# Means over the sample's cached pages: made in the attention stage by TensorE, or in the branch projection by VectorE

**Profile.** How to read it: one execution, slowest core, us unless ns; L and a number is a source line. 1 busy time by engine, 2 the same in 40 slices (tenths; PEclk the granted TensorE clock), 3 DMA queues, 4 the chain that set the end, 5 groups by cost and what they waited for, 6 DMA issues and landing times. The chain is left out here.

```text
span 2930.5 us, 31474 instructions
## 1 busy us (share of the span) xinstructions
PE 2104.9 (72%) x10991; PEld 1333.9 (46%) x10991; DVE 1498.4 (51%) x3579; ACT 613.1 (21%) x1798; POOL 1499.0 (51%) x1509
## 2 busy tenths in 40 slices
PE   8999988985967889957899956754267776653054
PEld 6788854674645567633354633321244442110010
DVE  4421033056989965256621478777666664015700
ACT  4331045023433210024521122311011010000000
POOL 1210000034445676556554677767657676546865
PEclk9999989987978999968899977866589887877567
DMA  5224452454763899988799979989989999999898
GB/s 183 87 82 142 139 199 104 165 172 165 272 204 123 323 399 375 373 323 295 283 379 375 336 253 391 412 304 354 367 322 392 364 366 350 403 383 359 315 373 304
DMA packets 209779, 843.31 MB, mean 288 GB/s; under 512 B 25752, under 2 KB 32728, under 8 KB 190104
## 3 DMA queue, kind: packets, MB, share of 16 engines
q0 software_dynamic: 170912, 644.95, 59.0%
q1 hardware_dynamic: 38712, 196.36, 18.2%
HBM read 821.80 MB, written 23.54 MB: 288 GB/s over the span
## 5 line engine op out<-in xcount | busy, mean ns | idle before, releaser
L3322 POOL DMA_INDIRECT e_ring<-in_peer_u,e_idx x576 | 669.4, 1162 | 423.2 <-DVE e_dot L3478 233.4
L3322 POOL DMA_INDIRECT e_ring<-in_peer_v,e_idxT x576 | 613.8, 1066 | 348.2 <-issue 162.0
L3478 DVE CUSTOM_DVE_ANT_0 e_ring<-e_ring,e_h 128x1024 f32<-128x1024 f32 x576 | 707.3, 1263 | 120.8 <-DMA e_ring<-in_peer_u,e_idx 53.2
L3389 PE MATMUL ps<-e_ring,e_wz 128*32 128x512 f32 x2304 | 361.6, 749 | 321.1 <-DMA e_ring<-in_peer_v,e_idxT 271.2
L3389 PEld LDWEIGHTS ps<-e_ring,e_wz 128*32 128x32 f32 x2304 | 76.8, 126 | 531.7 <-issue 513.4
L362 PE MATMUL ps<-hTb,wb 128*128 128x320 f32 x384 | 111.9, 447 | 0.0
L1685 POOL CAST ra_atf<-ra_at 128x32 f32<-128x32 uint32 x8 | 1.7, 212 | 173.8 <-DVE ra_hit L1678 173.8
L362 PEld LDWEIGHTS ps<-hTb,wb 128*128 128x128 f32 x384 | 73.8, 197 | 29.5 <-issue 3.8
L3521 DVE TENSOR_TENSOR e_x<-e_x,ps 128x512 f32<-128x512 f32 x10 | 6.4, 684 | 147.7 <-PE ps L3389 105.8
L1084 POOL MEMSET inda<- 128x256 f32 x1 | 0.3, 312 | 150.7 <-POOLq L3771 150.7
L641 POOL TENSOR_TENSOR sa_xdt<-xnata,dt 128x512 f32<-128x512 f32 x8 | 8.3, 1042 | 114.4 <-ACT mTa L504 98.1
(11 more groups left out here) (728 smaller groups left out, 4365.6 us busy)
## 6 DMA issues: line engine op xcount, KB each, us to landing
wb<-in_weights SPq DMA_DIRECT2D x63, 1024.0 KB, 4.9
e_ring<-in_weights SPq DMA_DIRECT2D x36, 1024.0 KB, 4.9
wb<-in_late_weights SPq DMA_DIRECT2D x6, 2048.0 KB, 9.2
room<-in_late_weights SPq DMA_DIRECT2D x6, 2048.0 KB, 15.0
h<-in_weights SPq DMA_DIRECT2D x11, 1024.0 KB
xs<-in_weights SPq DMA_DIRECT2D x10, 1024.0 KB
e_ring<-in_peer_u,e_idx POOLq DMA_INDIRECT x576
e_ring<-in_peer_v,e_idxT POOLq DMA_INDIRECT x576
```

Of the source, the lines that this page charges most:

```text
L3322: nc.gpsimd.indirect_dma_start(out=self.ring[:, self.slot(place), :], out_offset=None, in_=k.peer_u if kind == "u" else k.peer_v, in_offse ...
L3389: last = nc.tensor.matmul(k.ps[32 * b:32 * b + 32, self.SUMS + i, :], self.wz[:, at:at + 32], self.ring[:, self.slot(self.v_at[n]), 512 * ...
L3478: v.tensor_tensor_reduce(uu, uu, self.h[:, tile % 2, :], 1.0, 0.0, ALU.mult, ALU.add, self.dot[:, tile % 2, t:t + 1]).then_inc(self.dotted, 1)
```

**Timings so far.**

- time, median of 3 (lowest to highest): 2935.74 us (2935.3 to 2948.03)
- the profiled execution: time, span: 2932.19 us, 2930.5 us
- granted TensorE clock, mean over the span: 0.842
- PE, DVE, ACT, POOL busy: 72%, 51%, 21%, 51%
- HBM traffic over the span: 288 GB/s

**Computes.**

```python
past_cmp = pool_cmp[page_table].reshape(b, past // CMP_BLOCK, CMP_BLOCK, KV_HEADS, 2, ATTN_HEAD_DIM).mean(axis=2)
```

**Change tried.** The page work leaves the attention and its compressed stage (where the first two gathers were issued) and goes into the first half's branch `ba`. All gathers are issued there. VectorE adds up the 16 rows of a partition in one reduction a page (output 128x256, read as 16 values at a distance of 1 KB each), ahead of its share of a block; one matmul a page then takes the means over four partitions, ScalarE copies them out, and one DMA stores all eight pages at the stage's end instead of eight DMAs. The intermediate tiles lie in tiles that are idle in the first half.

```diff
--- before.py
+++ after.py
@@ -961,6 +961,7 @@
         k.w.enter(PAIRS * per, lambda i: (gated, 2 * (i // per) + 2) if i % per == 0 else
                   (projected, 2 * (i // per) + 2 if per == 2 else 2 * (i // per) + i % per))
         zgate = None if which else k.zgate_done
+        pages = Pages(nc, k, ctx) if g.first and not which else None
 
         @block.sync
         def _(sp):
@@ -970,11 +971,16 @@
                 k.w.feed(sp, k.w.first_in(3))
                 sp.wait_ge(x_kept, 16)
             k.w.feed(sp)
+            if pages:
+                pages.store(sp)
 
         @block.gpsimd
         def _(pool):
             for i in range(2 * KD):
                 ex.pool(i)
+            if pages:
+                for b in range(NB):
+                    pages.pool(b)
 
         @block.tensor
         def _(pe):
@@ -1013,6 +1019,12 @@
                 project(2 * n)
                 ex.pe(4 * n + 3)
                 project(2 * n + 1)
+                if pages and n:
+                    pages.pe(2 * n - 2)
+                    pages.pe(2 * n - 1)
+            if pages:
+                pages.pe(KD - 2)
+                pages.pe(KD - 1)
 
         @block.scalar
         def _(act):
@@ -1029,6 +1041,11 @@
                 if i:
                     ex.act(4 * n + 2)
                     ex.act(4 * n + 3)
+                if pages and m >= 4:
+                    pages.act(m - 4)
+            if pages:
+                for b in range(KD - 4, KD):
+                    pages.act(b)
 
         @block.vector
         def _(dve):
@@ -1040,6 +1057,8 @@
                     ex.dve(4 * n)
                     ex.dve(4 * n + 1)
                 ex.dve(4 * n + 2 + i)
+                if pages:
+                    pages.dve(m)
                 dve.wait_ge(sigmoids, m + 1)
                 if not which:
                     own(v.tensor_tensor(sig[:, m % 2, :], sig[:, m % 2, :], k.yr[:], ALU.mult))
@@ -1249,9 +1268,6 @@
         @block.gpsimd
         def _(pool):
             nc.gpsimd.memset(both[:], 0.0).then_inc(zeroed, 1)
-            if g.first:
-                for b in range(2):
-                    gather_pages(nc, k, k.cache_cmp_kv, b, k.page_room[b], k.page_ahead[b])
             for i in range(HOOKS):
                 ex.pool(i)
 
@@ -1391,15 +1407,7 @@
         ex = k.ex
         ex.plan(N, k.share["attn_prompt"])
         k.w.enter(0)
-        if g.first:
-            pages = Pages(nc, k, ctx)
-            assert N == NB * pages.STEPS
         block = ctx.enter_context(nc.Block(no_gpsimd_drain=True))
-
-        @block.sync
-        def _(sp):
-            if g.first:
-                pages.store(sp)
 
         def weights(u):
 
@@ -1415,8 +1423,6 @@
         def _(pool):
             for i in range(N):
                 ex.pool(i)
-                if g.first:
-                    pages.pool(i)
 
         @block.tensor
         def _(pe):
@@ -1474,8 +1480,6 @@
                     value((i - 3) // 2)
                 if i < N:
                     ex.pe(i)
-                    if g.first:
-                        pages.pe(i)
 
         def copy(eng, d, side, done):
             n = width(d)
@@ -1486,8 +1490,6 @@
             for i in range(N + 1):
                 if i < N:
                     ex.act(i)
-                    if g.first:
-                        pages.act(i)
                     n = width(i)
                     act.wait_ge(maxed, i + 1)
                     for u in (2 * i, 2 * i + 1):
@@ -1505,8 +1507,6 @@
                     for u in (2 * i, 2 * i + 1):
                         nc.scalar.activation(weights(u)[:, 0:n], weights(u)[:, 0:n], ACT.Copy,
                                              scale=wgt[:, u:u + 1]).then_inc(scaled, 1)
-            if g.first:
-                pages.copy(NB - 1)
 
         @block.vector
         def _(dve):
@@ -1544,8 +1544,6 @@
                     add((i - 6) // 4)
                 if i < N:
                     ex.dve(i)
-                    if g.first:
-                        pages.dve(i)
                     give(i)
             add(N // 4 - 1)
             dve.wait_ge(added, N // 4)
@@ -2262,99 +2260,64 @@
 
 
 
-    STEPS = 4
-
     def __init__(self, nc, k, ctx):
         self.nc, self.k = nc, k
-        sb = lambda n, s: ctx.enter_context(nc.sbuf_tensor("pg_" + n, s, F32))
         sem = lambda n: ctx.enter_context(nc.semaphore("pg_" + n))
-        self.ind, self.fold = sb("ind", [P, NCMP_S]), sb("fold", [P, NCMP_S])
-        self.part, self.mean = sb("part", [P, 2, KVW]), sb("mean", [NCMP_S, 2, 2, P])
-        self.ind_set, self.ind_done, self.own_s, self.folded, self.averaged, self.parted, self.summed, self.copied = (
-            sem(n) for n in ("ind_set", "ind_done", "own", "folded", "averaged", "parted", "summed", "copied"))
-        self.stored = [sem(f"stored{i}") for i in range(2)]
-
-    def pool(self, i):
+        self.part = k.ex.x1[:, 0:2 * KVW].rearrange("p (a c) -> p a c", a=2)
+        self.ind = k.ex.x1[:, 2 * KVW:2 * KVW + NCMP_S]
+        self.mean = k.xs[0:NCMP_S, :].rearrange("p (b c d) -> p b c d", b=NB, c=2)
+        self.ind_set, self.ind_done, self.reduced, self.summed, self.copied, self.stored = (
+            sem(n) for n in ("ind_set", "ind_done", "reduced", "summed", "copied", "stored"))
+
+    def pool(self, b):
         nc, k, pool, N = self.nc, self.k, self.nc.gpsimd, NCMP_S
-        b, step = divmod(i, self.STEPS)
-        if i == 0:
+        if b == 0:
+            for i in range(2):
+                gather_pages(nc, k, k.cache_cmp_kv, i, k.page_room[i], k.page_ahead[i])
             own = Link(pool, self.ind_set)
-            ind = self.ind[:]
+            ind = self.ind
             own(pool.memset(ind, 1.0 / CMP))
             own(pool.affine_select(out=ind, in_=ind, compare_op=ALU.is_ge, fill=0.0, base=0,
                                    pattern=[[-CMP // RUN, N]], channel_multiplier=1))
             pool.affine_select(out=ind, in_=ind, compare_op=ALU.is_ge, fill=0.0, base=CMP // RUN - 1,
                                pattern=[[CMP // RUN, N]], channel_multiplier=-1).then_inc(self.ind_done, 1)
-        if step == 2 and b + 2 < NB:
-            pool.wait_ge(self.averaged, b + 1)
+        if b + 2 < NB:
+            pool.wait_ge(self.reduced, b + 1)
             gather_pages(nc, k, k.cache_cmp_kv, b + 2, k.page_room[b % 2], k.page_ahead[b % 2])
 
-    def dve(self, i):
-        if i == 0:
-            v, k, fold, N = self.nc.vector, self.k, self.fold[:], NCMP_S
-            own = Link(v, self.own_s)
-            own(v.tensor_tensor(fold, k.ident[:, 0:N], k.ident[:, N:2 * N], ALU.add))
-            own(v.tensor_tensor(fold, fold, k.ident[:, 2 * N:3 * N], ALU.add))
-            v.tensor_tensor(fold, fold, k.ident[:, 3 * N:4 * N], ALU.add).then_inc(self.folded, 1)
-
-    def sums(self, b):
-
-        return self.k.ps[:, 6 + b % 2, 0:KVW]
+    def dve(self, b):
+        dve, v, k = self.nc.vector, self.nc.vector, self.k
+        dve.wait_ge(k.page_ahead[b % 2], 16 * (b // 2 + 1))
+        if b >= 2:
+            dve.wait_ge(self.summed, b - 1)
+        v.tensor_reduce(self.part[:, b % 2, :], k.page_room[b % 2].rearrange("p (r c) -> p c r", c=KVW), AX.X,
+                        ALU.add).then_inc(self.reduced, 1)
 
     def means(self, b):
-        return self.k.ps[0:NCMP_S, 4, KVW * (b % 2):KVW * (b % 2) + KVW]
-
-    def pe(self, i):
-        nc, k, pe, N = self.nc, self.k, self.nc.tensor, NCMP_S
-        b, step = divmod(i, self.STEPS)
-        if i == 0:
+        return self.k.ps[0:NCMP_S, 6 + b % 2, 0:KVW]
+
+    def pe(self, b):
+        nc, pe = self.nc, self.nc.tensor
+        if b == 0:
             pe.wait_ge(self.ind_done, 1)
-        if step < 2:
-            if step == 0:
-                pe.wait_ge(k.page_ahead[b % 2], 16 * (b // 2 + 1))
-                if b >= 2:
-                    pe.wait_ge(self.parted, b - 1)
-            for r in range(8 * step, 8 * step + 8):
-                c = N * (r % 4)
-                last = nc.tensor.matmul(self.sums(b)[c:c + N], self.ind[:], k.page_room[b % 2][:, KVW * r:KVW * r + KVW],
-                                        start=(r < 4), stop=(r >= RUN - 4), skip_group_check=True)
-            if step == 1:
-                last.then_inc(self.averaged, 1)
-        if step == 3:
-            pe.wait_ge(self.parted, b + 1)
-            if b == 0:
-                pe.wait_ge(self.folded, 1)
-            if b >= 2:
-                pe.wait_ge(self.copied, b - 1)
-            nc.tensor.matmul(self.means(b), self.fold[:], self.part[:, b % 2, :], start=True,
-                             stop=True).then_inc(self.summed, 1)
-
-    def act(self, i):
-        act, a = self.nc.scalar, self.nc.scalar
-        b, step = divmod(i, self.STEPS)
-        if step == 2:
-            act.wait_ge(self.averaged, b + 1)
-            if b >= 2:
-                act.wait_ge(self.summed, b - 1)
-            a.copy(self.part[:, b % 2, :], self.sums(b)).then_inc(self.parted, 1)
```

(24 more changed lines are left out.)

**Predicted.** The prediction took TensorE and a chain of engines in turn to bound the attention, and TensorE the branch projection. 2936 - 11 (attention) + 7 (lag and tail) = 2932 us; predicted 2933, range 2924 to 2951.

**Outcome.** Run time went up by 1.2%.

| | kernel before | changed kernel |
|---|---|---|
| median | 2936.03 us (10 runs, 2924.61 to 2955.69) | 2972.64 us (10 runs, 2964.6 to 2986.53) |
| ratio | 1 | 1.0124, 95% interval 1.0096 to 1.0153 |
| profiled execution: time, span | 2932.19, 2930.5 us | 2985.9, 2984.2 us |

The change makes the kernel slower by 1.24%, 28 to 45 us by the interval. One statement made ahead of the result has to be put right first: the page work does not go into `ba`, the branch projection behind the attention. The condition in the diff is `g.first and not which`, and `which` is 0 for `bs`, the branch projection of the state-space half, which runs long before the attention. `bs` has per pair of blocks two gate projections (3.5 us each) and two branch projections over 16 slices (7 us each); it was 85.8 us long before, from 233.8 to 319.6 us.

A forecast was written before the change was run, and what follows sets the result against it.

The forecast's parts named there:

- 11 us won in the attention: First half's attention: about 1.4 us of page matmuls in the way per page, eight pages, 11 us less.
- 7 us lost in the branch stage: Branch projection taking over the page work: 3 us for the lag and 4 for the tail, 7 in all.
- 3 for gathers that lag: Start of the branch stage: first gather takes 8 us to land, weights share the DMA engines; 3 us added.
- 4 for the last mean and its store: End of the branch stage: last mean, its copies and the store come after the last projection; 4 us added.
- VectorE's sums fitting into its idle time: Branch stage: eight pages of sums, 36 us, fit into the 50.0 us VectorE waits for projections.
- a buffer's cycle of gather and reduction: Branch stage: gather 9 and sum 4.5 us, about 7 us a page with two buffers, like TensorE's 7.1 a block.
- 4.5 us forecast from a maximum over neighbours: VectorE's sum of a page: 4096 elements at 1.11 ns each, from a 2112-element reduction of 2353 ns; about 4.5 us.
- the way to a slower kernel: Sum's 1 KB stride doubles it to 9 us: branch stage 25 us longer, kernel about 2950; slower by over 0.5%: 0.15.

The follow-up runs named there:

- second profile of the changed kernel: The changed kernel without an edit, timed and traced again beside the kernel before on another chip: 2963.9 us against 2935.6, ratio 1.0109.

**Why the prediction was wrong.**

The forecast was 2933 us (2924 to 2951; its sum gives 2932): 11 us won in the attention, 7 us lost in the branch stage that takes the work over. Measured: 2972.64 us, 36.6 us slower than before.

The main cause, and the step that failed: the 7 us for the branch stage, 3 for gathers that lag and 4 for the last mean and its store. They rested on VectorE's sums fitting into its idle time, and left out a wait that makes TensorE and VectorE take turns. The stage grew by 47.3 us, from 85.8 to 133.1. The partial sums have two places. A place comes free when TensorE has done a page's matmul, and TensorE issues that matmul behind the 14 us of branch projections of the next pair of blocks. The reduction stands in VectorE's order ahead of the merge that frees a bank of PSUM for TensorE's next gate projection. So VectorE waited 54.9 us in three pieces for matmuls, TensorE then waited for reductions, and the last two reductions ran alone at the stage's end. Some 5 us of the 47.3 are the lower clock (0.58 and 0.57) at which TensorE came out of two of its waits. With the matmuls moved ahead of the projections, and nothing else changed, the stage took 97.4 us, and the kernel was 0.36% slower than before instead of 1.24%. With eight places for the partial sums and every matmul left in place it took 95.3 us, and the kernel could not be told from the kernel before (1.0008, 0.9978 to 1.0038). The prediction had compared sums of work (36 us of VectorE in idle time of 50 us) and a buffer's cycle of gather and reduction, and had not followed the reduction's wait for its output's place to where the matmul that frees it stands in TensorE's order.

Where the work goes: the prediction put it into the branch projection behind the attention, 57 us long. It goes into the one of the state-space half, 86 us long. That was a misreading of one condition in the diff. It made the 3 us for lagging gathers wrong: the gathers began 75 us ahead of the first reduction, and in the changed kernel no reduction waited for one. The rows read for the stage were those of the wrong one. It does not carry the miss: there was more room than the prediction thought, and with the wait gone the work fits into it but for 10 to 12 us.

The reduction's length: 4.5 us forecast from a maximum over neighbours at 1.11 ns an element, 7.07 us measured, 57 us in all instead of 36. The strided read is the reason: over neighbours the same instruction took 4.42 us. The prediction had named the stride as the way to a slower kernel, with 9 us a page and 2950 us. The size was between, but the mechanism that it would need, VectorE as the bound of the stage, did not occur: VectorE was busy for 64 us of 133. The long reduction makes each turn longer; with the short one the stage took 117.0 us, 16 us less. The Trainium skill has the rule, in "SBUF — State Buffer", section "Door 1: The DMA port swizzle": reads that go to a new line of 16 bytes each time pay for it, so fp32 may stride up to 4 elements freely. Here the stride is 256 elements, and the runs agree that it costs: 1.73 against 1.08 ns an element. No run here tries a shorter stride.

The attention: 11 us forecast, 2.7 won (6.0 in the second profile of the changed kernel). The mechanism was right: at the full clock a step with value matmuls took 2.76 us, where one with page matmuls had taken 3.72. What was left out is TensorE's clock. Before, with the page matmuls, the attention was granted 0.93 of 2.4 GHz; without them 0.73, with 32 us at 0.50, that is 1.2 GHz. Busy time by window in the changed kernel's attention (us busy and instructions for PE, PEld, DVE, ACT, POOL, then granted clock, DMA share, GB/s):

```profile
459.60:467.60 8.00, 6.36 (x34) 3.22 (x33) 3.86 (x15) 5.47 (x24) 0.00 (x0) 0.71 0.00 1
467.60:475.60 8.00, 6.71 (x32) 3.59 (x32) 3.42 (x14) 5.42 (x24) 0.00 (x0) 0.50 0.00 0
475.60:483.60 8.00, 6.14 (x34) 3.71 (x32) 3.67 (x15) 5.04 (x23) 0.00 (x0) 0.50 0.01 2
483.60:491.60 8.00, 7.07 (x36) 3.65 (x34) 3.46 (x13) 5.43 (x23) 0.00 (x0) 0.50 0.00 0
491.60:499.60 8.00, 6.59 (x31) 3.43 (x28) 3.08 (x9) 4.44 (x15) 0.00 (x0) 0.50 0.01 2
499.60:507.60 8.00, 5.95 (x38) 2.73 (x36) 4.39 (x14) 6.40 (x21) 0.00 (x0) 0.99 0.00 0
```

For 32 us TensorE runs at the lower level, although it counts as busy for 6 to 7 of 8 us. A part of that busy time is the low clock itself, under which the same score matmuls take 0.80 us instead of 0.49. With 16 groups of matmuls whose results are thrown away put into the gaps of the attention, the clock was 1.00 and the attention took 83.9 us: 9.5 less than with those gaps empty, and 12.8 less than before the change, a part of which may be the clock, 0.93 then. So the page matmuls had been paying for part of their time by keeping the clock up, and taking them away gave at least half of the gain back (12.8 us possible, 2.7 and 6.0 had). "TensorE: Matmul & The Clock Gate" in the Trainium skill, section "What's actually happening", says that the gate follows how busy the array has been of late. These runs agree: 0.71 with the gaps empty, 1.00 with them filled.

The tail: 4 us forecast for the last matmul, copies and store. With the matmuls early, the stage ended 7.1 us after its last projection instead of 1.9, so 5.2: right in size. In the changed kernel it was 21, for the two reductions that had been held back.

What stays open: from the out stage on, the first profile of the changed kernel lies 45.5 us behind, while the medians differ by 36.6; with eight places it is 5.8 against 0.8. Single executions of the kernel before spread over 36 us on one chip (2903.58 to 2939.3), so a small give-back later in the span can neither be shown nor excluded.

**What to carry to other kernels.**

When work moves to an idle engine, do not compare only its length with the idle time. For every buffer that it writes, find the instruction that frees the buffer and what stands ahead of that instruction in its engine's order. Two places are two only if they are freed as fast as they are filled: here six places more, or each pair of page matmuls moved ahead of 14 us of projections, were worth 36 to 38 us of a stage. And small matmuls in TensorE's gaps are not pure cost: before taking them away, look at the granted clock of the stretch, and expect some of the gain to go if it was near full only because of them.

**What the runs showed of the hardware.**

VectorE's sum over 16 fp32 values at a distance of 1 KB in SBUF took 7.00 to 7.24 us for 128x4096 elements, over neighbours 4.41 to 4.42: a factor of 1.6. TensorE's granted clock in one stretch of the kernel, the attention, was 0.71 with gaps and 1.00 with the gaps filled, and the stretch went from 93.4 to 83.9 us although TensorE had two thirds more matmul records in it.
